# The running sums of a depthwise convolution: from SBUF to two PSUM banks

## The diff under test

The array `cacc` goes. The sums of tile `c` stand in PSUM bank 2 + c % 2, one behind the other, each 130 columns. ScalarE writes its first taps there, and a tap of VectorE reads `uc` from SBUF and its sum from PSUM and writes back to PSUM. The last tap writes its result to `cvo` in SBUF, and the two closing additions take one input from PSUM each. The number of taps and their order stay.

```diff
-        cacc = place("cacc", [P, 2, 2, W1], at=where["qx"])
...
+        def partial(c, n):
+
+            return ps[:, 2 + c % 2, n * W1 + 2:(n + 1) * W1]
...
                     if n == 0:
-                        fn(cacc[:, c % 2, n, 2:W1], u, ACT.Identity, scale=prm[:, tap:tap + 1],
+                        fn(partial(c, n), u, ACT.Identity, scale=prm[:, tap:tap + 1],
                            bias=prm[:, cf + CFP * c + 2:cf + CFP * c + 3])
                     else:
-                        fn(cacc[:, c % 2, n, 2:W1], u, ACT.Copy, ss("c_f"), scale=prm[:, tap:tap + 1])
+                        fn(partial(c, n), u, ACT.Copy, ss("c_f"), scale=prm[:, tap:tap + 1])
...
                 for n in range(PE_TAPS + 2, W_CONV):
                     u = uc[:, c, 4 + n:4 + n + W1 - 2]
-                    out = cacc[:, c % 2, (n - PE_TAPS) % 2, 2:W1]
+                    held = partial(c, (n - PE_TAPS) % 2)
+                    out = cvo[:, c, 2:W1] if n == W_CONV - 1 else held
                     if n >= PE_TAPS + 4:
                         dve.wait_ge(ss("dve_step"), steps[0] - 1)
-                    stt(out, u, taps_of(c, 3 + n), out, ALU.mult, ALU.add, ss("dve_step"))
+                    stt(out, u, taps_of(c, 3 + n), held, ALU.mult, ALU.add, ss("dve_step"))
                     steps[0] += 1
...
-                sums = cacc[:, c % 2, :, 2:W1]
-                ready(tt(sums[:, 0, :], sums[:, 0, :], sums[:, 1, :], ALU.add))
+                total = cvo[:, c, 2:W1]
+                ready(tt(total, partial(c, (W_CONV - 2 - PE_TAPS) % 2), total, ALU.add))
                 dve.wait_ge(ss("c_pe"), c + 1)
-                tt(cvo[:, c, 2:W1], ps[:, 4 + c % 2, 0:W1 - 2], sums[:, 0, :], ALU.add, ss("c_o"))
+                tt(total, ps[:, 4 + c % 2, 0:W1 - 2], total, ALU.add, ss("c_o"))
```

## The program it belongs to

```python
def conformer_conv(h, buf, w1, b1, dw, dwb, ln_g, ln_b, w2, b2):
    a, gt = jnp.split(h @ w1 + b1, 2, axis=-1)
    u = a * jax.nn.sigmoid(gt)
    full = jnp.concatenate([buf.astype(u.dtype), u], axis=1)
    c = layernorm(causal_dwconv(full, dw) + dwb, ln_g, ln_b)
    return jax.nn.silu(c) @ w2 + b2, full[:, -(CONV_W - 1):]
```

## The kernel as it stood

| quantity | value |
|---|---|
| time, median of 3 runs | 924.07 us (921.47 to 940.09) |
| the profiled execution's own time | 919.38 us |
| its span, slowest core (core 7) | 917.6 us |
| spans of the 8 cores | 907.2 to 917.6 us |
| busy, share of the span: TensorE, VectorE, ScalarE, GpSimd | 93%, 42%, 30%, 18% |
| chain that ended last: TensorE, VectorE, DMA | 78%, 9%, 7% |
| of that chain, VectorE on `cacc` (line 1450) | 6% |
| busy in 640 to 660 us: TensorE, VectorE, ScalarE, GpSimd | 16.41, 19.83, 3.37, 7.70 of 20.00 us |

### Its profile

How to read it: one execution, slowest core, us unless ns; L and a number is a source line. 1 busy time by engine, 2 the same in 40 slices (tenths; PEclk the granted TensorE clock), 3 DMA queues, 4 the chain that set the end, 5 groups by cost and what they waited for, 6 DMA issues and landing times.

```text
span 917.6 us, 13540 instructions; the slowest of 8 cores (907.2 to 917.6 us)
## 1 busy us (share of the span) xinstructions
PE 853.1 (93%) x5654; PEld 795.1 (87%) x5654; DVE 384.4 (42%) x777; ACT 272.6 (30%) x588; POOL 167.1 (18%) x106
## 2 busy tenths in 40 slices
PE   3899899999998999998999999998878989999996
PEld 3779788879996889888999999998777969899996
DVE  1949960001136753325143432029994243344401
ACT  4816312130042442224134432012124322344400
POOL 3436803032012221022001102004315000000000
PEclk9999999999999898998999999999999998999999
DMA  8823422024073429871567878755455694688860
GB/s 264 300 82 114 116 91 69 24 69 145 1 224 113 136 68 286 302 215 48 184 185 256 261 236 241 240 169 171 151 168 172 194 347 140 209 298 285 295 234 24
DMA packets 44013, 163.54 MB, mean 178 GB/s; under 512 B 5136, under 2 KB 6192, under 8 KB 42160
## 3 DMA queue, kind: packets, MB, share of 16 engines
q1 hardware_dynamic: 38496, 136.87, 47.0%
q0 software_dynamic: 4016, 18.37, 6.5%
q10 hardware_dynamic: 1440, 7.43, 2.5%
HBM read 156.43 MB, written 6.22 MB: 177 GB/s over the span
## 4 chain that ended last, share of the span: by engine, by line
PE 78%; DVE 9%; DMA 7%; ACT 2%; issue 2%; POOL 1%; ACTq 0%; SPq 0%; DVEq 0%; POOLq 0%
PE ps L657 32%; PE ps L621 13%; PE ps L995 10%; DVE cacc L1450 6%; PE ps L699 5%; PE ps L583 4%; DMA pgk<-in_ck,pt 4%; PE ps L597 4%; DMA prm<-in_par 2%; PE ps L882 1%; DMA raw_wh<-in_wts 1%; PE ps L934 1%; PE ps L966 1%; PE ps L745 1%; PE ps L872 1%
## 5 line engine op out<-in xcount | busy, mean ns | idle before, releaser
L657 PE MATMUL ps<-Hn,raw_wl 128*128 128x164 f32 (+1 forms) x880 | 120.5, 297 | 7.7 <-DVE uc L1450 4.9
L657 PEld LDWEIGHTS ps<-Hn,raw_wl 128*128 128x128 f32 x880 | 117.4, 192 | 9.8 <-issue 8.9
L657 PE MATMUL ps<-Hn,raw 128*128 128x164 f32 (+1 forms) x848 | 113.4, 293 | 2.8 <-DVE uc L1450 2.6
L657 PEld LDWEIGHTS ps<-Hn,raw 128*128 128x128 f32 x848 | 110.8, 190 | 3.5 <-issue 3.4
L1450 DVE SCALAR_TENSOR_TENSOR frow<-U,prm,frow 128x164 f32<-128x164 f32 (+1 forms) x176 | 59.9, 382 | 110.1 <-ACT frow L1056 110.1
L440 POOL TENSOR_TENSOR wl<-raw,wh 128x1024 fp32r<-128x1024 f32 x32 | 80.4, 2522 | 126.1 <-ACT wh L1056 125.9
L621 PE MATMUL ps<-wh,xh 128*128 128x512 f32 x176 | 70.3, 399 | 1.2 <-ACT mv L1056 1.2
L621 PE MATMUL ps<-wh,xl 128*128 128x512 f32 x176 | 69.6, 395 | 0.0
L621 PE MATMUL ps<-wl,xh 128*128 128x512 f32 x176 | 69.2, 393 | 0.0
L1447 DVE TENSOR_TENSOR X<-ps,X 128x164 f32<-128x164 f32 (+1 forms) x40 | 12.6, 316 | 130.5 <-PE ps L995 79.5
L1450 DVE SCALAR_TENSOR_TENSOR cacc<-uc,prm,cacc 128x130 f32<-128x130 f32 x184 | 63.1, 421 | 1.1 <-ACT cacc L1056 0.9
(11 more groups left out here) (271 smaller groups left out, 1396.9 us busy)
## 6 DMA issues: line engine op xcount, KB each, us to landing
raw<-in_wts SPq DMA_DIRECT2D x140, 512.0 KB, 4.7
raw_wl<-in_wts SPq DMA_DIRECT2D x92, 512.0 KB, 4.7
raw_wh<-in_wts SPq DMA_DIRECT2D x28, 512.0 KB, 4.7
xk<-in_xk ACTq DMA_DIRECT2D x4, 1026.0 KB, 24.1
out_mk<-mkT POOLq DMA_DIRECT2D x2, 1024.0 KB, 8.4
out_mv<-mv POOLq DMA_DIRECT2D x2, 1024.0 KB, 11.2
cmk<-in_cmk POOLq DMA_DIRECT2D x2, 1024.0 KB, 7.1
cmv<-in_cmv POOLq DMA_DIRECT2D x2, 1024.0 KB, 9.6
```

What stands on the lines that cost most here:

```text
L657: ins = mm(ps[:, bank(t), 0:n], w[:, k * P:(k + 1) * P], rhs(k), start=k == 0, stop=k == KC - 1)
```

## A guess before measuring

The prediction took VectorE to set the pace in the convolution module: 15 us of standstill, less 3.5 us for TensorE and 1 us for PSUM, about 10.5 us off, giving 913 us, with a range of 905 to 923 us.

## Timing with the edit

New time over old: 0.9854, so faster.

The kernel after the change takes 909.06 us (median of 4 runs, 907.57 to 914.02) against 923.76 us for the kernel before on the same chip: a ratio of 0.9854, with a 95% interval of 0.9812 to 0.9897. That is 14.7 us less by the medians, and 9.5 to 17.4 us less by the interval. The ratio is that of the fast runs, and so leaves out one slow run of the kernel before (940.09 us), which its median includes.

A forecast was written before the change was run, and what follows sets the result against it.

The forecast's parts named there:

- the cause: Convolution module: VectorE sets the pace, and its taps with both inputs in SBUF stand still beside GpSimd's operations.
- the standstill: Convolution taps on VectorE: five tiles lose about 3 us each beside GpSimd, some 15 us that the change frees.
- the price of PSUM: VectorE's taps with a PSUM input: about the same cost, 355 ns against 349 ns, with 1 us allowed in all.
- what TensorE would take back: Five tiles with a memory unit: TensorE becomes the limit, 8.0 against about 7.3 us, giving back 3.5 us.
- the way to a slower kernel: PSUM write-back and re-read lengthen each of 184 taps by 100 ns or more, giving back 18 us; about 930 us.
- nothing behind the module: Behind the convolution: nothing takes the gain of about 10.5 us back, as the layer norm waits for the last tile.

## Afterwards

### Why the prediction's time was right, and three of its terms were not

The change was to the sums of the depthwise convolution, moved from SBUF to PSUM, and the prediction was 913 us, with 905 to 923 us as its range; 909.06 us was measured. The direction and the cause were right. Three terms of the sum were off: the standstill, the price of PSUM, and what TensorE would take back.

**The cause.** The prediction said that VectorE sets the pace in the convolution and that its taps, with two SBUF inputs, stand still beside GpSimd's operations, while one with a PSUM input does not. The main cause of the 14.7 us is this: the stage of the convolution (from its first gating operation to the last addition into `cvo`) fell from 76.8 to 63.8 us on every core, because taps of up to 2.5 us became taps of 0.35 us. With the sums left in SBUF, but GpSimd's operations replaced by fills that read nothing, the stage took 63.5 us; with the sums in SBUF and only the other input in PSUM it took 63.9 us; with every second tap back on two SBUF inputs it took 75 us again. The Trainium skill, "SBUF — State Buffer", section "Who interferes with whom", states that a VectorE instruction with two SBUF inputs contends with a GpSimd instruction that reads SBUF and not with one that only writes it. The same page of the Trainium skill, section "Summary: rules for kernel authors", states that the second one to issue blocks fully until the first finishes. The runs agree on all three: 0.35 us for a tap with two SBUF inputs beside a fill, 2.17 us beside a subtraction that had begun before it, ending 0.16 us after it. GpSimd seems to wait in its turn: before the change, a building of diagonals that began in the midst of 19 taps took 3.16 us, against 1.47 us after the change, while these taps took their usual 5.13 us. No run was made for that direction.

**The size of the standstill.** The prediction put it at about 15 us and let all of it go. The stage had 16.0 us of it: 76.8 us less the 63.8 us after, plus 3.4 us still lost after the change, less 0.8 us by which the taps became shorter and plus 0.4 us of a new wait for TensorE. What was left after the change, 3.4 us, lies in operations that the change does not touch. The mask, a multiplication of 128x36 elements behind each gate, has both inputs in SBUF, and three of its eight executions took 1.08, 1.81 and 1.11 us instead of 0.20 us:

```profile
616.16 1.08 DVE L1450 TENSOR_TENSOR uc<-uc,con 128x36 f32<-128x36 f32 x1
...
623.50 1.81 DVE L1450 TENSOR_TENSOR uc<-uc,con 128x36 f32<-128x36 f32 x1
...
661.20 1.11 DVE L1450 TENSOR_TENSOR uc<-uc,con 128x36 f32<-128x36 f32 x1
```

Before the change two of the eight had stood still, with 1.09 and 1.05 us. The prediction did not count them, neither in the loss nor in what remains.

**The price of PSUM.** The prediction allowed 1 us in all for it, and named taps longer by 100 ns as the way to a slower kernel. A tap with its sum in PSUM costs no more than one from SBUF: 19 of them take 5.03 us instead of 5.11 us, and a whole tile 7.17 us (626.93 to 634.10 us) instead of 7.27 us (680.75 to 688.02 us, an undisturbed tile of the kernel before), so 0.8 us less over eight tiles.

**TensorE as the next limit: the step that failed.** The prediction said that in the five tiles with a memory unit (a set of products for the memory keys and values, put between the tiles) TensorE, at 8.0 us a tile, becomes the limit against VectorE's 7.3 us, and gives back 3.5 us. The chain after the change (start us, us, engine, tile, line) shows TensorE's work:

```profile
611.15 8.91 PE ps L660 x64
620.06 1.34 PE ps L1019 x12
621.39 4.68 PE ps L660 x32
626.08 1.34 PE ps L1019 x12
627.42 2.83 PE ps L586 x24
...
656.22 4.45 PE ps L660 x32
660.67 1.34 PE ps L1019 x12
662.01 2.80 PE ps L600 x12
664.81 4.47 PE ps L660 x32
669.28 0.03 issue
...
669.37 0.40 DVE uc L1453
```

The timeline of VectorE shows two of its gates, those of tile 2 and of the last tile:

```profile
631.87 0.38 DVE L1453 SCALAR_TENSOR_TENSOR uc<-ps,prm,sg 128x164 f32<-128x164 f32 x1
...
669.37 0.39 DVE L1453 SCALAR_TENSOR_TENSOR uc<-ps,prm,sg 128x164 f32<-128x164 f32 x1 [0.41 <-PE ps L660]
```

A tile costs TensorE even more than was said, 4.45 + 1.34 + 2.80 = 8.6 us, because the diagonals take 1.34 us and not 0.7 us. TensorE indeed works without a gap from 611.15 to 669.28 us. But it starts with a lead, which the prediction left out. The products of tile 2 were done at 626.08 us, while VectorE gated that tile at 631.87 us, 5.8 us later. The five tiles with a memory unit each take 1.4 us longer on TensorE than on VectorE, about 7 us in all, and a mask operation held VectorE up by 0.9 us among them. So the lead was just used up, and at the last gate VectorE waited 0.41 us. So TensorE took back 0.4 us and not 3.5 us; priced without the lead, but with the measured 8.6 us a tile, it would have been 7 us. It still is what ends the stage: with GpSimd's operations replaced in the kernel after the change by fills that read nothing, VectorE was rid of its last 3.4 us of standstill, its last three gates waited 3.2 us for TensorE instead, and the stage became only 0.4 us shorter.

**The sum.** 16.0 us of standstill, less 3.4 us that stayed, plus 0.8 us of shorter taps, less 0.4 us of waiting, gives the 13.0 us of the stage, against a forecast of 10.5 us. That the forecast came so near is in part luck: it had 2.4 us too much for the standstill that goes, and took off 3.1 us too much for TensorE and 1.8 us too much for PSUM. The prediction said that nothing behind the module would take a part of it back. On average over the cores the part behind the stage took 2.1 us longer in the one profiled execution, of which 0.2 to 1.2 us go together with a lower granted clock right behind the stage on five cores (0.51 to 0.72); on the three cores with 1.00 the layer norm was no later than before. The rest of the 2.1 us stays open. The measured 14.7 us has an interval of 9.5 to 17.4 us, which holds the 13.0 us of the stage as well as the 10.5 us of the forecast.

### What to carry to other kernels

Where VectorE sets the pace, compare the longest duration of an operation with its median: a median of 0.35 us beside a longest of 2.5 us says that something else holds it, and the timeline of GpSimd says what. Putting either tensor input into PSUM frees the operation at no cost in these rows, but every operation in the stretch has to be moved, since one left with two SBUF inputs can still wait out the rest of GpSimd's operation, as a mask of 0.20 us did with 1.81 us. Before pricing the next limit, see how far ahead the other engine is when the stretch begins: a lead pays for several slower tiles.

### What the runs showed of the hardware

- Reading a 128x130 tile from PSUM and writing it back there, in one VectorE operation, took 350 ns (176 taps), as against 349 ns for the median from SBUF to SBUF, and a series of them was slightly denser (5.03 against 5.11 us for 19).
- The one-value-per-partition factor read from SBUF is not a second SBUF input in this sense: with it, a sum in SBUF and the third operand in PSUM, no tap of 184 was over 355 ns beside GpSimd's reads.
- GpSimd seems to wait too. In the kernel before, the building of diagonals that met a run of SBUF taps at 624.97 us took 3.16 us, and ended 1.4 us after VectorE's gate with a PSUM input had begun; after the change it took 1.47 us. Spans on GpSimd are rough, so this is a reading and not a measurement.
- In the 6 us behind the stage TensorE's granted clock was 0.51 to 0.72 on five cores and 1.00 on three, though TensorE had been busy for the same 2.8 us of the last 6 us of the stage on all eight.
